# Five pairs of input-projection panels as seven block products per pair of row tiles, hosted in attention and retention

### What does this kernel compute?

```python
h = rmsnorm(x, g_norm); z = h @ w_in          # 1024 -> 6656 columns, 13 panels of 512
qa, ka, va, qb, kb, vb, gb, gate_a, gate_b = jnp.split(z, _IN_CUTS, axis=-1)
att = band_attention_prompt(qa, ka, va, rel_bias)    # 8 heads, own chunk and the 8 before it
ret, s_new = retention_prompt(rope(qb), rope(kb), vb, log_g)   # 4 heads, state of 128x256
xp = xp + merge_out(att, ret, gb, gate_a, gate_b, ...)   # then the experts, the embedding, the last norm
```

### What does the change do?

The ten panels that are not the attention's are taken as five pairs, and the 1,024 prompt rows as four pairs of row tiles. A pair of tiles and a pair of panels, with the inner 1,024 cut in two, is a 2 by 2 block product; it is made of seven block products (Strassen's form, Winograd's variant) of 4 slabs each instead of eight. The sample tile has four block products per pair. The weight differences are made by GpSimd (the first pair's by VectorE), the row differences by GpSimd in stage A, which now normalises rows before it splits them; they are stored to DRAM. VectorE evicts all block products and combines them. Attention now comes first and hosts 312 slabs; the prompt retention hosts 26 slabs per tile, the sample retention 48, the sample attention 72. Keys and values stay on chip from stage A on. Cut to its core (first the new class of the hosted work):

```diff
+GROUPS = ((CQB, CKB), (CVB, CVB + BANK), (CGB, CGB + BANK), (CGA, CGA + BANK), (CGT, CGT + BANK))
+FORMS = ("11", "21", "T2", "T3", "T1", "T4", "22")
+SAMPLE_FORMS = (0, 1, 4, 6)
+PAIRS = PT // 2
+SLABS = KD // 2
+PRODUCTS = [(g, f, j) for g in range(len(GROUPS)) for f in range(len(FORMS)) for j in range(PAIRS + (f in SAMPLE_FORMS))]
+STEPS = [(t, h) for t in range(PT) for h in range(HA)]
+RUNS = [8 if r < 4 else 10 for r in range(len(STEPS) // 2)]
+RETAIN = [(7, 6, 7, 6)] * PT
+RETAIN_SAMPLES = [4, 12, 8, 4, 4, 4, 4, 8]
+STREAMS = [(5, 4)] * DEC_B
...
+    def load(self, sp, u):
+        if u >= len(PRODUCTS):
+            return
+        c = self.c
+        g, f, j = PRODUCTS[u]
+        if u >= 4:
+            sp.wait_ge(self.unit_done, u - 3)
+        if f in (2, 3, 4, 6) and j < PAIRS:
+            src = row(c.sx, 4 * j + {4: 0, 2: 1, 3: 2, 6: 3}[f])
+        else:
+            t = NT - 1 if j == PAIRS else 2 * j + (f == 5)
+            half = f in (1, 5, 6)
+            src = row(c.hx, t)[:, half * D:(half + 1) * D]
+        sp.dma_start(self.hx_f[:, u % 4].rearrange("p a k n -> p (a k n)"), src).then_inc(self.hx_in[u % 4], 16)
...
+    def mix(self, eng, op, g, name):
+        b, raw, before = self.buffer[g], self.raw, len(FORMS) * (g - 1)
+        out, one, other, count = {"T1": ("T1", "12", "11", 1), "T2": ("T2", "22", "T1", 2), "T4": ("T4", "T2", "21", 3), "T3": ("12", "22", "12", 4)}[name]
+        for n in (one, other):
+            if n in self.w_in:
+                eng.wait_ge(self.w_in[n], 16 * (g + 1))
+        if count > 1:
+            eng.wait_ge(self.mixed, 4 * g + count - 1)
+        if g and name != "T3":
+            self.finished(eng, before + {"T1": 3, "T2": 4, "T4": 5}[name])
+        op(raw[b[out]], raw[b[one]], raw[b[other]], ALU.subtract).then_inc(self.mixed, 1)
...
+    def split_hi(self, act, q, piece):
+        g, f = divmod(q, len(FORMS))
+        name = FORMS[f]
+        if name in self.w_in:
+            act.wait_ge(self.w_in[name], 16 * (g + 1))
+        else:
+            act.wait_ge(self.mixed, 4 * g + {"T1": 1, "T2": 2, "T4": 3, "T3": 4}[name])
+        self.finished(act, q - 2)
+        self.c.nc.scalar.activation(self.high_x[q % 2][:, piece], self.raw[self.buffer[g][name]][:, piece], ACT.Copy).then_inc(self.hi_ready, 1)
+    def split_lo(self, dve, q, piece):
+        g, f = divmod(q, len(FORMS))
+        name = FORMS[f]
+        n = self.buffer[g][name]
+        dve.wait_ge(self.hi_ready, 4 * q + piece + 1)
+        dve.wait_ge(self.mixed, 4 * g + {"11": 1, "21": 3, "T2": 3, "T3": 4, "T1": 2, "T4": 3, "22": 4}[name])
+        self.c.nc.vector.tensor_tensor(self.raw_x[n][:, piece], self.raw[n][:, piece], self.high_f[q % 2][:, piece], ALU.subtract).then_inc(
+            self.lo_ready, 1)
...
+    def evict(self, dve, u):
+        g, f, j = PRODUCTS[u]
+        V, bank = self.c.nc.vector, self.c.psum[:, 6 + u % 2, :]
+        sample = j == PAIRS
+        dve.wait_ge(self.unit_done, u + 1)
+        if self.before[u] is not None:
+            dve.wait_ge(self.z_out, self.outs[self.before[u]])
+        if u in self.stores:
+            n = self.stores[u]
+            if n >= 2:
+                dve.wait_ge(self.z_stored[n % 2], 16 * (n // 2))
+            z = self.zs[:, n % 2]
+        U, W = (self.V, None) if sample else (self.U[:, j], self.W[:, j])
+        if f == 0:
+            V.tensor_copy(U, bank).then_inc(self.z_out, 1)
+        elif f == 1:
+            V.tensor_tensor(z, U, bank, ALU.add).then_inc(self.z_out, 1)
+        elif f == 2:
+            V.tensor_tensor(U, U, bank, ALU.add).then_inc(self.z_out, 1)
+        elif f == 3:
+            V.tensor_tensor(W, U, bank, ALU.add).then_inc(self.z_out, 1)
+        elif f == 4:
+            if not sample:
+                V.tensor_tensor(z, W, bank, ALU.add).then_inc(self.z_out, 1)
+            V.tensor_tensor(U, U, bank, ALU.add).then_inc(self.z_out, 1)
+        elif f == 5:
+            V.tensor_tensor(z, W, bank, ALU.subtract).then_inc(self.z_out, 1)
+        else:
+            V.tensor_tensor(z, U, bank, ALU.add).then_inc(self.z_out, 1)
...
+    def products(self, pe, slot, start=0, end=99):
+        c = self.c
+        for i in range(self.first[slot] + start, min(self.first[slot] + end, self.first[slot + 1])):
+            u, k = divmod(i, SLABS)
+            g, f, j = PRODUCTS[u]
+            q = len(FORMS) * g + f
+            if k == 0:
+                pe.wait_ge(self.hx_in[u % 4], 16 * (u // 4 + 1))
+                if u >= 2:
+                    pe.wait_ge(self.z_out, self.outs[u - 2])
+            if u == self.form_first[q]:
+                pe.wait_ge(self.lo_ready, 4 * q + k + 1)
+            last = split_product(c.nc, c.psum[:, 6 + u % 2, :], self.hx_x[:, u % 4, 0, k], self.hx_x[:, u % 4, 1, k],
+                                 self.high_x[q % 2][:, k], self.raw_x[self.buffer[g][FORMS[f]]][:, k], k == 0, k == SLABS - 1)
+            if k == SLABS - 1:
+                last.then_inc(self.unit_done, 1)
...
```

Stage A, normalising and row sums (a new instruction for each slab of rows), then the hosting in attention and retention:

```diff
+            def normalized(t):
...
+                for kk in range(KD):
+                    ins = nc.vector.scalar_tensor_tensor(hT[:, b, kk], xT[:, b, kk], c.g_mix[:, kk:kk + 1], ps[:, 7, b * P:(b + 1) * P],
+                                                         ALU.mult, ALU.mult)
...
+            def summed(j):
+                pool.wait_ge(*hT_ready(2 * j + 1))
...
+                    nc.gpsimd.tensor_tensor(sums[:, m], one, other, op).then_inc(sum_ready, 1)
...
+        for r, (t, f) in enumerate(pairs):
...
+            head(t, 2 * f)
+            maximum(t, 2 * f)
+            H.evicts(dve, r, 0, 2)
+            head(t, 2 * f + 1)
+            maximum(t, 2 * f + 1)
+            H.evicts(dve, r, 2, 5)
+            for h in (2 * f, 2 * f + 1):
+                normalized(t, h)
...
+            H.evicts(dve, r, 5)
+            H.splits_lo(dve, r)
...
+            H.products(pe, r, 0, RUNS[r] - (held if r + 1 == len(pairs) else 0))
...
+        for t in range(PT):
+            first, second, third, fourth = slots(t)
+            H.products(pe, first)
+            if t == 0:
+                c.last_weighted()
+            q_transposed(t)
+            k_transposed(t)
+            H.products(pe, second)
+            scores(t)
+            H.products(pe, third)
+            outputs(t)
...
+            states(t)
+            H.products(pe, fourth)
...
+        for t in range(PT):
+            first, second, third, fourth = slots(t)
+            rotate_q(t + 1)
+            hosted(first)
+            transposed(t)
+            rotate_k(t + 1)
+            hosted(second)
+            masked(t)
+            hosted(third)
+            normed(t, lambda: states(t, fourth))
...
```

More of the change, by code:

```diff
@@ L365, in stage_ab @@
+    c.bias_ready = c.sem("bias_ready")
     w_in = [c.sem(f"a_w{n}_in") for n in range(6)]
[L366 to L373, removed]
@@ L385, in stage_ab @@
[L385 to L391, removed]
@@ L402, in stage_ab @@
[L402 to L434, removed]
+    sum_ready, sum_hi_ready, sum_lo_ready = (c.sem(f"a_sum_{n}") for n in ("ready", "hi_ready", "lo_ready"))
+    sum_lo_stored = [c.sem(f"a_sum_lo_stored{n}") for n in range(4)]
+    sum_hi_stored = [c.sem(f"a_sum_hi_stored{n}") for n in range(2)]
@@ L436, in stage_ab, with slab, half @@
+    table = c.at(KV + 8 * 1024 - SKEW - 260, 2 * CLIP + 1, parts=HA)
+    c.rounded("a_x", hx)
+    c.rounded("a_sums", sums, sums_hi)
+    c.rounded("a_w", *(a[:, n] for a in (w, w_hi) for n in range(6)))
+    def slab(b, low, kk):
+        return c.exact(hx[:, b, kk // 4, low, kk % 4 * P:(kk % 4 + 1) * P])
+    def half(ap, b, h):
+        return ap[:, b, 4 * h:4 * h + 4].rearrange("p k n -> p (k n)")
     with nc.Block() as block:
@@ L439, in _, with root @@
             s.credit(pool)
-            pool.wait_ge(ident_in, 32)
-            def tile(t, b, ahead):
+            pool.wait_ge(ident_in, 48)
+            def root(t):
+                b = t % 2
                 pool.wait_ge(*ms_ready(t))
[L444 to L447, removed]
@@ L448, in _ @@
-            tile(0, 0, True)
-            r.credit(pool)
-            for t in range(1, NT):
-                tile(t, t % 2, True)
+                pool.wait_ge(*diag_ready(t - 2))
+                nc.gpsimd.tensor_tensor(rstd[:, b:b + 1], ms[:, b:b + 1], c.half[:, 0:1], ALU.pow).then_inc(*rstd_ready.inc)
+            def summed(j):
+                pool.wait_ge(*hT_ready(2 * j + 1))
+                a11, a12, a21, a22 = half(hT, 0, 0), half(hT, 0, 1), half(hT, 1, 0), half(hT, 1, 1)
+                for m, (one, other, op) in enumerate(((a21, a22, ALU.add), (sums[:, 0], a11, ALU.subtract), (a11, a21, ALU.subtract),
+                                                      (a12, sums[:, 1], ALU.subtract))):
+                    if j:
+                        pool.wait_ge(sum_lo_stored[m], 16 * j)
+                    if m in (1, 3):
+                        pool.wait_ge(sum_ready, 4 * j + m)
```

(249 more changed lines are left out.)

1479 lines of the change are left out of this document (680 added, 799 removed).

### Where does the old version spend its time?

How to read it: one execution, slowest core, us unless ns; L and a number is a source line. 1 busy time by engine, 2 the same in 40 slices (tenths; PEclk the granted TensorE clock), 3 DMA queues, 4 the chain that set the end, 5 groups by cost and what they waited for, 6 DMA issues and landing times. The chain is left out here.

```text
span 1933.7 us, 26372 instructions
## 1 busy us (share of the span) xinstructions
PE 1846.9 (96%) x9524; PEld 1512.5 (78%) x9524; DVE 1124.6 (58%) x1389; ACT 838.4 (43%) x1017; POOL 203.9 (11%) x235
## 2 busy tenths in 40 slices
PE   6999999999899999999999998899999999999698
PEld 5888888876677777777888886688888888888586
DVE  5344333343344454435445435789988998988674
ACT  4223000010343443434222213677778777877442
POOL 1000212120000000001322001200000000000320
PEclk9999999999899999999999998899999999999899
DMA  9656110169779765496334427699999999998852
GB/s 340 233 179 258 60 71 35 71 239 336 284 268 331 242 212 206 177 390 229 122 139 157 172 108 316 251 387 402 398 391 392 405 396 400 398 403 336 282 195 77
DMA packets 122270, 497.32 MB, mean 257 GB/s; under 512 B 17872, under 2 KB 33752, under 8 KB 99416
## 3 DMA queue, kind: packets, MB, share of 16 engines
q1 hardware_dynamic: 111360, 469.24, 65.0%
q0 software_dynamic: 7200, 18.88, 2.8%
q10 hardware_dynamic: 3640, 8.26, 1.1%
HBM read 411.53 MB, written 92.14 MB: 260 GB/s over the span
## 5 line engine op out<-in xcount | busy, mean ns | idle before, releaser
L2667 DVE TENSOR_TENSOR expert_w_rounded<-arena,expert_w_rounded 128x2048 fp32r<-128x2048 f32 x126 | 283.1, 2288 | 33.6 <-ACT expert_w_rounded L2602 31.6
L162 PE MATMUL psum<-expert_w_rounded,expert_x_rounded 128*128 128x512 f32 x640 | 249.4, 390 | 0.0
L2602 ACT ACTIVATE expert_w_rounded<-arena 128x2048 fp32r<-128x2048 f32 x126 | 233.9, 1911 | 0.5 <-ACT arena L2321 0.5
L161 PE MATMUL psum<-expert_w_rounded,expert_x_rounded 128*128 128x512 f32 x504 | 202.0, 401 | 0.0
L163 PE MATMUL psum<-expert_w_rounded,expert_x_rounded 128*128 128x512 f32 x504 | 197.0, 391 | 0.0
L161 PE MATMUL psum<-host_w_rounded,host_x_rounded 128*128 128x512 f32 x432 | 176.2, 408 | 10.6 <-DMA host_x_rounded<-hx_scratch 6.4
L162 PE MATMUL psum<-host_w_rounded,host_x_rounded 128*128 128x512 f32 x432 | 170.1, 394 | 0.0
L163 PE MATMUL psum<-host_w_rounded,host_x_rounded 128*128 128x512 f32 x432 | 170.0, 394 | 0.0
L162 PEld LDWEIGHTS psum<-expert_w_rounded,expert_x_rounded 128*128 128x128 f32 x640 | 120.4, 188 | 23.2
L1333 DVE SCALAR_TENSOR_TENSOR arena<-psum,arena 128x640 f32<-128x640 f32 (+4 forms) x64 | 41.8, 652 | 158.6 <-PE psum L1506 158.6
L2602 ACT ACTIVATE first_gate_rounded<-arena 128x2048 fp32r<-128x2048 f32 x64 | 119.0, 1916 | 1.4 <-DMA arena<-w_down_e 1.4
(11 more groups left out here) (318 smaller groups left out, 3819.8 us busy)
## 6 DMA issues: line engine op xcount, KB each, us to landing
arena<-w_gate_e SPq DMA_DIRECT2D x32, 2048.0 KB, 17.4
arena<-w_up_e SPq DMA_DIRECT2D x32, 2048.0 KB, 17.3
arena<-w_down_e SPq DMA_DIRECT2D x32, 2048.0 KB, 15.9
host_x_rounded<-hx_scratch SPq DMA_DIRECT2D x54, 1024.0 KB, 5.8
y_scratch<-arena SPq DMA_DIRECT2D x49, 512.0 KB, 13.2
z_scratch<-arena SPq DMA_DIRECT2D x54, 256.0 KB, 5.8
arena<-w_in SPq DMA_DIRECT2D x6, 2048.0 KB, 10.8
arena<-x_all SPq DMA_DIRECT2D x18, 512.0 KB, 5.8
```

The lines of the kernel that those rows point to most:

```text
L161: nc.tensor.matmul(out, x_hi, w_hi, start=first, stop=False)
L162: nc.tensor.matmul(out, x_hi, w_lo, start=False, stop=False)
L2602: nc.scalar.activation(c.exact(his[0 if last_down(n, e) else n][:, half, :]), halves[b][n][:, half, :], ACT.Copy).then_inc(*w_hi_ready[n].inc)
L2667: nc.vector.tensor_tensor(c.exact(raw), raw, c.high(his[0 if last_down(n, e) else n][:, half, :]), ALU.subtract).then_inc(*w_lo_ready[n].inc)
```

### How long did it take before?

| what | value |
|---|---|
| time, median of 3 runs | 1940.43 us (1937.9 to 1943.56) |
| the profiled execution | span 1933.7 us; its own time is not listed beside the three runs |
| busy share of the span: TensorE, VectorE, ScalarE, GpSimd | 96%, 58%, 43%, 11% |
| TensorE busy, windows of 48 to 50 us from 48 to 387 us | all of each window |
| TensorE busy, 387 to 435, 435 to 484, 484 to 532, 532 to 580 us | 43.8, 44.9, 40.9, 46.4 us |
| TensorE busy, 580 to 677 and 677 to 774 us | all of each window |
| TensorE busy, 774 to 870 us | 90.6 of 96 us |
| VectorE, 40 slices of the span, busy tenths of slices 5 to 18 | 3 3 3 3 4 3 4 4 4 5 4 4 5 4 |

### What was predicted before the run?

The prediction took TensorE to set the end where the change acts. Its sum was 1940 - 54 (matmuls) - 13 (waits) + 3 (normalising) + 15 (stalls) + 14 (junctions) = 1905 us, range 1878 to 1942.

### What happened to the run time?

Slower: a run takes 3.9% more time than it did.

The changed kernel took 2015.88 us (2013.31 to 2016.02), the kernel before 1939.83 us beside it: a ratio of 1.0387, 95% interval 1.0369 to 1.0405. By that ratio it is 75 us slower; the forecast was 35 us faster. The profiled execution's span is 2014.2 us, 80.5 us more than that of the profiled execution before (1933.7 us).

A forecast was written before the change was run, and what follows sets the result against it.

The forecast's parts named there:

- 240 matmuls fewer at 0.227 us: In retention's hosted work: 2,160 matmuls become 1,920, 32 slabs per tile become 26, saving 54 us.
- VectorE is busy for three to five tenths: In the slices read, VectorE has room, so 160 combinations at about 0.68 us and splits at 0.69 us per quarter fit.
- 10 us of stall in retention and 5 in attention: VectorE's ordered queue stalls TensorE 1 to 1.5 us per retention tile, 10 us, and 5 us in attention.
- The strongest case against: Softmax and group norm delay each of 160 combinations about half a microsecond: 80 us in place of 15, ending at 1970.
- Normalising the rows before the first projection: At the kernel's start, may add about 3 us to the 17.8 us wait for the first weights, which stays.
- Two junctions with new gaps: Projection to attention, first pair's weights late, 8 us; retention to sample attention, keys no longer hidden behind hosted work, 6 us.
- 13 us of waits removed: Keys and values on chip end waits of 8.7 and 4.2 us at the old start of attention and of hosted work.

### Why was the prediction wrong?

The main cause of the slowdown: the 240 products that Strassen's form saves are gone (54 us), but TensorE, which had no pause in retention before, now waits there for VectorE's evictions, 44 of 268 us, and those stand in VectorE's ordered queue behind single long hold-ups of three kinds: splits that stand still while GpSimd makes weight differences, waits for the retention's reloaded rows, and waits for a store buffer. With three edits against them together (differences left out, rows loaded a tile earlier, stores issued at once) the kernel took 1956.63 us against 1937.55 us before (ratio 1.0093); without them 2015.88 against 1939.83 us (1.0387): 57 of the 75 us. Loading the retention's rows a tile earlier gave 16 us of it, issuing stores at once 12 us (32 us both together), and leaving out GpSimd's weight differences 25 us on top of the two, although the 16 plain loads in their place raised VectorE's waits for store buffers from 9.9 to 36.5 us.

Point by point:

- *240 matmuls fewer at 0.227 us, 54 us.* Right: 1,920 hosted products, a slab of three still every 0.68 us where nothing holds it.
- *VectorE is busy for three to five tenths, so 160 combinations of block products at 0.68 us and the splits of the weights at 0.69 us fit, at a price of 10 us of stall in retention and 5 in attention.* This is the step that failed: the stall was sized from an average busy share. The price of a combination held (0.685 us), and VectorE did have room (183 of 268 us busy in retention). But retention came 70 us above 198 us, its old time less the saving, and attention 28 us above its old time. A busy share says nothing of how long one instruction can stand at the head of an ordered queue: 9.5 us for two splits while GpSimd made two differences, up to 5.5 us for rows between two tiles and 8.9 us for the first, up to 7 us for a store buffer, while a PSUM bank has to come free in 2.7 us. The forecast priced no such wait; the splits were costed as if GpSimd stood still (0.69 us; measured 0.996 us in the mean).
- *The strongest case against: each of the 160 combinations reaches TensorE half a microsecond late, 1970 us.* The direction was right, the mechanism not borne out: in retention the 44 us are 13 pauses, ten of them over 2 us. With the combinations cut to an eighth of their columns, and the rest of the changed kernel as it was, VectorE had 81 us less work, and the kernel was only 21 us faster, while VectorE's waits for stores and rows grew by 23 us. What the amount of work costs where nothing holds VectorE up was not run.
- *No cost of TensorE's clock.* Missing. In retention the granted clock was 0.91 against 1.00, that is 48 us of the stage at the lower of the two levels, in nine stretches that each follow a pause of 2.5 to 8.6 us; a slab there starts every 1.28 us in place of 0.68. By an estimate from these figures that is some 17 of the 70 us. It shrank with the pauses: with all three edits the clock was 0.97. It was read from the traces, not tested by a run of its own.
- *Normalising the rows before the first projection makes the start 3 us later.* The first stage, the attention's projection, took 16.8 us more. The first product came 0.9 us earlier (at 16.8 us), but TensorE then paused for 7.2, 2.9 and 1.5 us; the first two are waits for VectorE's diagonal of row norms, the longest one behind the weights' splits, which VectorE works off first. Some 6 of the 16.8 us were not traced.
- *Two junctions with new gaps, 8 us before attention and 6 us before the sample attention, for 13 us of waits removed.* The old waits of 8.7 and 4.2 us did go. The new ones were 13.9 us before attention (not for the first weights, as forecast: the last query tile is stored, and its store waited for, before the first is read back) and 12.2 us before the sample's keys: 26 us in place of 14, and only read from the trace.

What stays open: with all three edits retention still takes 230 us instead of 198, and the kernel is still slower than before. In that stage TensorE pauses for 18 us and, by the same estimate, loses some 6 us to the clock; VectorE still waits there for the first tile's late rows (10.1 us) and for store buffers (13.7 us), beside extra loads that put the DMA share at 0.83. The other 8 us of the stage, and what the kernel would take with the hold-ups really gone, are not known.

### What carries over to other kernels?

Before giving an ordered engine the evictions that TensorE needs within a few microseconds, list what else stands in its queue and the longest time that each can stand at its head: a wait for a DMA, a wait for a store buffer, an instruction that another engine can hold up. The busy share only says whether the work fits, not whether it is on time. Where a hosted product loop replaces work that TensorE did without a pause, count a new pause as time and add what the clock takes after it: here 44 us of pauses brought some 17 us more.

### What did the runs show of the hardware?

- Some of VectorE's instructions stood still while GpSimd worked on a 128x2048 difference (4.6 us): 128x512 splits, with both inputs in SBUF, took up to 5.08 us instead of 0.68, a 128x640 softmax scaling 4.63 instead of 0.55 us. VectorE's 180 evictions and combinations, with an input in PSUM, took 0.672 to 0.693 us each, also the nine that started while a difference was running (0.677 to 0.689 us). With GpSimd's differences left out no split took over 1.22 us. The Trainium skill, page "SBUF — State Buffer", section "SBUF: two separate sides", says that VectorE and GpSimd share a port pair as an exclusive lock, taken by VectorE's two-port modes or by an instruction with two inputs in SBUF against a GpSimd instruction that reads there; the loser waits for the whole instruction. These traces agree: splits (two inputs in SBUF) were held for up to 5.08 us, the combinations (one input in SBUF) weren't, at 0.693 us or less. The scaling has one tensor input; in which mode it ran, no trace here shows.
- Plain loads are not a free stand-in for on-chip work: 16 loads of 1 MB in place of 74 us of GpSimd work made the kernel 11 us slower; VectorE waited 29.5 us longer for store buffers and 21.3 us longer for rows.
- After the 13.9 us pause before attention the granted clock was low: the first four slabs there started 1.28 to 1.45 us apart in place of 0.68 us, before the pace came back (the first product of each slab; the lines between are left out):

```profile
205.24 1.12 PE L1068 MATMUL psum<-arena 64*128 64x64 f32 x8 [13.95 <-DMA arena<-qT_scratch]
206.28 0.79 PE L161 MATMUL psum<-host_w_rounded,host_x_rounded 128*128 128x512 f32 x1
...
207.73 0.63 PE L161 MATMUL psum<-host_w_rounded,host_x_rounded 128*128 128x512 f32 x1
...
209.01 0.63 PE L161 MATMUL psum<-host_w_rounded,host_x_rounded 128*128 128x512 f32 x1
...
210.29 0.52 PE L161 MATMUL psum<-host_w_rounded,host_x_rounded 128*128 128x512 f32 x1
...
211.11 0.40 PE L161 MATMUL psum<-host_w_rounded,host_x_rounded 128*128 128x512 f32 x1
...
211.80 0.39 PE L161 MATMUL psum<-host_w_rounded,host_x_rounded 128*128 128x512 f32 x1
```
